# Angle reduction moved into the opening, eleven late modulation sums moved beside the second attention

## The diff under test

The angles' steps are issued one or two at a time between VectorE's other instructions of the opening, in a scratch space inside `proj`; positions and frequencies are loaded earlier, and ScalarE takes the sines at the opening's end. The projection takes 24 late jobs, the second attention the last 11, with one transfer of a job ahead of each store of zeros and a scaling after each odd unit from the eighth on. The first attention sends 21 stores of zeros, the second 11.

```diff
-LATE_FIRST, LATE_SECOND = 20, 15
+LATE_FIRST, LATE_SECOND = 24, 11
...
     def reduce(self, dve):
...
+        step(nc.vector.tensor_copy(self.posf[:], self.posi[:]))
+        yield
+        for t in range(T):
+            step(nc.vector.tensor_scalar(ang[:, t, :], self.freq, self.posf[:, t:t + 1], None, ALU.mult))
+            yield
+        for out, quarter in ((self.cos, 0.25), (self.sin, 0.0)):
...
+            nc.vector.tensor_scalar(out, red, -3.1415925, None, ALU.max).then_inc(self.reduced.sem, 1)
+            yield
...
 # projection_stage
                 late.scale(act, LATE_FIRST // (2 * PIECES))
             late.scale(act, LATE_FIRST - late.scaling)
-            turned.sines(act)
...
-                    if n + 1 == count and t == 0:
-                        turned.reduce(dve)
...
 # attention_stage
+            if late is not None:
+                @block.gpsimd
+                def _(pool):
+                    late.add(pool, LATE_SECOND)
...
                     if u >= 2:
                         copy(u - 2)
+                    if late is not None and u >= H1 and u % 2:
+                        late.scale(act, 1)
...
 # opening_stage
+                turned_by.sines(act)
...
+                dve.wait_ge(*positions_full(32))
                 mean(0)
+                reduce_some(3)
                 mean(1)
+                reduce_some(2)
                 invert(0)
                 mean(2)
+                reduce_some(3)
                 invert(1)
                 mean(3)
+                reduce_some(3)
...
                         pieces.split_low(dve, first + n * PIECES + q)
+                        if n > 1:
+                            reduce_some(2)
...
+                reduce_some(21)
...
 # mla_stages, queries and keys
-                    late.load(sp, LATE_SECOND)
                     pieces.load_ahead(sp, 0)
...
-                    late.add(pool, LATE_SECOND)
...
-                        late.scale(act, (LATE_SECOND + T - 1) // T)
...
-        attention_stage(core, units, QK1 ** -0.5, prepare, aside=lambda sp: aside(sp, range(E // 2)))
+        attention_stage(core, units, QK1 ** -0.5, prepare, aside=lambda sp: aside(sp, range(E - LATE_SECOND)))
...
 # dsa_stages
+        def transfers(sp):
+            for i in range(LATE_SECOND):
+                late.load(sp, 1)
+                aside(sp, range(E - LATE_SECOND + i, E - LATE_SECOND + i + 1))
+
+        attention_stage(core, units, HD ** -0.5, alibi, aside=transfers, late=late)
+        late.close()
```

More of the change, by code:

```diff
@@ L381, with __init__ @@
 class Angles:
-    def __init__(self, core, posi, posf, freq, cos, sin):
+    def __init__(self, core, posi, posf, freq, cos, sin, tmp):
         self.core, self.posi, self.posf, self.freq, self.cos, self.sin = core, posi, posf, freq, cos, sin
@@ L388, in __init__ @@
         n = T * (ROPE // 2)
-        self.tmp = [core.junk[:, 0, i * n:(i + 1) * n].rearrange("p (t h) -> p t h", t=T) for i in range(3)]
+        self.tmp = [tmp[:, i * n:(i + 1) * n].rearrange("p (t h) -> p t h", t=T) for i in range(3)]
     def reduce(self, dve):
@@ L393, in reduce, with projection_stage @@
         step = self.core.step("angle_step", dve, chains)
-        step(nc.vector.tensor_copy(self.posf[:], self.posi[:]))
-        angles(self.core, step, self.posf, self.freq, self.cos, self.sin, self.tmp)
-        dve.sem_inc(self.reduced.sem, 1)
+        magic = 1.5 * 2.0 ** 23
+        c1 = 6.28125
+        c2 = float(np.float32(np.round((2 * np.pi - c1) * 2 ** 21) / 2 ** 21))
+        c3 = float(np.float32(2 * np.pi - c1 - c2))
+        ang, turns, red = self.tmp
+        step(nc.vector.tensor_copy(self.posf[:], self.posi[:]))
+        yield
[3 more added lines that the diff above has]
+        for out, quarter in ((self.cos, 0.25), (self.sin, 0.0)):
+            step(nc.vector.tensor_scalar(turns, ang, 1.0 / (2 * np.pi), quarter, ALU.mult, ALU.add))
+            yield
+            step(nc.vector.tensor_scalar(turns, turns, magic, None, ALU.add))
+            yield
+            step(nc.vector.tensor_scalar(turns, turns, magic, None, ALU.subtract))
+            yield
+            step(nc.vector.scalar_tensor_tensor(out=red, in0=turns, scalar=-c1, in1=ang, op0=ALU.mult, op1=ALU.add))
+            yield
+            step(nc.vector.scalar_tensor_tensor(out=red, in0=turns, scalar=-c2, in1=red, op0=ALU.mult, op1=ALU.add))
+            yield
+            step(nc.vector.scalar_tensor_tensor(out=red, in0=turns, scalar=-c3, in1=red, op0=ALU.mult, op1=ALU.add))
+            yield
+            step(nc.vector.tensor_scalar(red, red, quarter * 2 * np.pi, 3.1415925, ALU.add, ALU.min))
+            yield
+            nc.vector.tensor_scalar(out, red, -3.1415925, None, ALU.max).then_inc(self.reduced.sem, 1)
+            yield
         close(chains)
     def sines(self, act):
-        act.wait_ge(*self.reduced(1))
+        act.wait_ge(*self.reduced(2))
         self.core.nc.scalar.activation(self.cos, self.cos, ACT.Sin)
         self.core.nc.scalar.activation(self.sin, self.sin, ACT.Sin)
-        self.reduced.passed(1)
-def projection_stage(core, pieces, hT, xT, cols, widths, proj, late, turned):
+        self.reduced.passed(2)
+def projection_stage(core, pieces, hT, xT, cols, widths, proj, late):
     nc = core.nc
@@ L595, in residual_stage @@
     close(chains)
[L598 to L617, removed]
 def rotate(nc, step, dst, src, cos, sin, tmp, heads, half):
@@ L640, in warm_up, with attention_stage @@
         core.nc.tensor.matmul(core.psum[:, 7, :], core.ident[:], core.mask[:], start=True, stop=True)
-def attention_stage(core, units, scale, prepare=None, warm=False, aside=None):
+def attention_stage(core, units, scale, prepare=None, warm=False, aside=None, late=None):
     nc = core.nc
@@ L794, in turn_stage, with opening_stage @@
     taken_d.passed(n // 2)
-def opening_stage(core, pieces, x, diag, xT, cols, silu_c, posi, late, W):
+def opening_stage(core, pieces, x, diag, xT, cols, silu_c, posi, late, turned_by, W):
     nc, stats = core.nc, core.stats
     raw, wide, product, taken = core.event("silu_c"), core.event("c_wide"), core.event("product"), core.event("product_taken")
-    c_full, ident_full, rows_full, others_full = core.event("c_full"), core.event("ident_full"), core.event("b_rows_full"), core.event("others_full")
+    c_full, ident_full, rows_full, others_full, positions_full = core.event("c_full"), core.event("ident_full"), core.event("b_rows_full"), core.event("others_full"), core.event("positions_full")
     x_full = [core.event(f"x_full{t}") for t in range(T)]
@@ L838, in _ @@
                 act.dma_start(core.ident[:], W["ident"]).then_inc(ident_full.sem, 16)
+                act.dma_start(posi[:], W["pos_cols"]).then_inc(positions_full.sem, 16)
+                act.dma_start(core.freq1[:], W["freq1"]).then_inc(positions_full.sem, 16)
                 act.dma_start(b_rows[:], W["b_ada"][0, 0:2 * D].rearrange("(n m) -> n m", m=BANK)).then_inc(rows_full.sem, 16)
                 act.dma_start(gain[:], W["g_pre_mix"]).then_inc(rows_full.sem, 16)
-                act.dma_start(posi[:], W["pos_cols"]).then_inc(others_full.sem, 16)
                 act.dma_start(core.mask[:, S - P:S], W["causal"]).then_inc(others_full.sem, 16)
-                act.dma_start(core.freq1[:], W["freq1"]).then_inc(others_full.sem, 16)
                 def square(t):
@@ L878, in _ @@
                 late.first_rows(act, W)
-                act.wait_ge(*others_full(48))
+                turned_by.sines(act)
+                act.wait_ge(*others_full(16))
             @block.vector
@@ L911, in _, with reduce_some @@
                 nc.vector.tensor_tensor(rows[1][:], b_rows[:], rows[0][:], ALU.subtract).then_inc(row_low.sem, 1)
+                reducing = turned_by.reduce(dve)
+                def reduce_some(n):
+                    for _ in range(n):
+                        next(reducing, None)
+                dve.wait_ge(*positions_full(32))
                 mean(0)
+                reduce_some(3)
                 mean(1)
+                reduce_some(2)
                 invert(0)
                 mean(2)
+                reduce_some(3)
                 invert(1)
                 mean(3)
+                reduce_some(3)
                 invert(2)
@@ L992, in opening_stage @@
     raw.passed(4); wide.passed(3); product.passed(count); taken.passed(count); row_high.passed(1); row_low.passed(1); picked.passed(1)
-    c_full.passed(16); ident_full.passed(16); rows_full.passed(32); others_full.passed(48)
+    c_full.passed(16); ident_full.passed(16); rows_full.passed(32); others_full.passed(16); positions_full.passed(32)
     for s in x_full:
@@ L1085, in load, with mla_stages @@
         sp.dma_start(self.wkv[:], W["w_kv_b"][0]).then_inc(self.weights_full.sem, 16)
-def mla_stages(core, proj, y, hT, cos, sin, latent, prepare, aside, late, pieces):
+def mla_stages(core, proj, y, hT, cos, sin, latent, prepare, aside, pieces):
     nc, stats = core.nc, core.stats
```

(19 more changed lines are left out.)

## What the kernel has to compute

```python
cond = jax.nn.silu(c)
mod = cond @ w_ada[l] + b_ada[l]
sh1, sc1, gt1, sh2, sc2, gt2 = [m[:, None, :] for m in jnp.split(mod, 6, axis=-1)]
h = rms_norm(x, g_pre_mix[l]) * (1.0 + sc1) + sh1
proj = h @ w_in[l]
y_mla = mla_attention(c_q, c_kv, k_rope, positions, ...)    # rope(): cos and sin of pos * freqs
y_dsa = dsa_attention(q_d, k_d, v_d, q_idx, k_idx, w_idx, positions)
mix = jnp.concatenate([y_mla, y_dsa], axis=-1) @ w_o[l]
x = x + gt1 * rms_norm(mix, g_post_mix[l])
h2 = rms_norm(x, g_pre_ffn[l]) * (1.0 + sc2) + sh2
ffn = moe_ffn(h2, ...)
x = x + gt2 * rms_norm(ffn, g_post_ffn[l])
```

## Where the time went without the edit

| | |
|---|---|
| median of three runs | 3215.28 us (3213.18 to 3215.5) |
| the profiled execution | 3210.79 us, span 3209.0 us |
| TensorE, VectorE, ScalarE, GpSimd busy | 2891.6, 2179.8, 1628.0, 179.7 us |

### Profiler output for the unedited kernel

One profiled execution on the slowest core, in us unless ns is written; L12 is line 12 of the kernel. 1 busy time (PEld: TensorE's weight loads), 2 busy tenths in 40 slices (PEclk: granted clock), 3 DMA queues, 4 the chain that ended last, 5 costly groups with the idle time before them and its releaser, 6 DMA issues. The chain is left out here.

```text
span 3209.0 us, 40964 instructions
## 1 busy us (share of the span) xinstructions
PE 2891.6 (90%) x13449; PEld 2290.4 (71%) x13449; DVE 2179.8 (68%) x3059; ACT 1628.0 (51%) x2117; POOL 179.7 (6%) x137
## 2 busy tenths in 40 slices
PE   8758896389999999999999598899999998899998
PEld 6535574378888888888887375578888765588887
DVE  5759544489999999999998654645444465554454
ACT  6333322278888888888886334433222334342232
POOL 2440000200000000000000300000000000000000
PEclk9766567699999999999999699999999999999999
DMA  7348622389999999999998421123332320133222
GB/s 268 117 152 287 242 77 112 117 333 381 384 391 389 375 390 390 382 382 390 391 381 326 170 79 53 52 87 99 99 99 85 124 61 27 58 114 98 82 96 92
DMA packets 292798, 660.39 MB, mean 206 GB/s; under 512 B 21850, under 2 KB 146538, under 8 KB 292676
## 3 DMA queue, kind: packets, MB, share of 16 engines
q1 hardware_dynamic: 275890, 603.45, 51.2%
q0 software_dynamic: 10816, 37.11, 3.1%
q10 hardware_dynamic: 5970, 18.21, 1.4%
HBM read 583.12 MB, written 75.58 MB: 205 GB/s over the span
## 5 line engine op out<-in xcount | busy, mean ns | idle before, releaser
L1507 DVE TENSOR_TENSOR weights_low<-pieces,weights_high 128x1024 fp32r<-128x1024 f32 x768 | 891.6, 1226 | 72.4 <-ACT weights_high L1500 63.0
L1500 ACT ACTIVATE weights_high<-pieces 128x1024 fp32r<-128x1024 f32 x768 | 804.7, 1061 | 202.5 <-PE banks L378 201.8
L376 PE MATMUL banks<-weights_high,xT_high 128*128 128x512 f32 x1024 | 403.0, 394 | 1.3 <-DVE weights_low L1507 1.3
L377 PE MATMUL banks<-weights_low,xT_high 128*128 128x512 f32 x1024 | 399.6, 390 | 0.0
L378 PE MATMUL banks<-weights_high,xT_low 128*128 128x512 f32 x1024 | 399.4, 390 | 0.0
L2122 ACT ACTIVATE weights_high<-pieces 128x1024 fp32r<-128x1024 f32 x192 | 200.8, 1053 | 323.1 <-DMA pieces<-in_w_up 249.6
L2126 DVE TENSOR_TENSOR weights_low<-pieces,weights_high 128x1024 fp32r<-128x1024 f32 x192 | 233.6, 1223 | 128.4 <-ACT weights_high L2122 127.4
L376 PE MATMUL banks<-hT_high,weights_high 128*128 128x512 f32 x704 | 282.3, 401 | 2.8 <-DVE hT_low L3148 2.8
L377 PE MATMUL banks<-hT_low,weights_high 128*128 128x512 f32 x704 | 274.7, 390 | 0.0
L378 PE MATMUL banks<-hT_high,weights_low 128*128 128x512 f32 x704 | 274.5, 390 | 0.0
L376 PEld LDWEIGHTS banks<-weights_high,xT_high 128*128 128x128 f32 x1024 | 192.8, 188 | 52.9 <-issue 13.6
(11 more groups left out here) (448 smaller groups left out, 4677.0 us busy)
## 6 DMA issues: line engine op xcount, KB each, us to landing
pieces<-in_w_mlp SPq DMA_DIRECT2D x768, 512.0 KB, 7.5
expert_out<-mask SPq DMA_DIRECT2D x32, 1536.0 KB, 15.2
pieces<-in_w_up SPq DMA_DIRECT2D x64, 512.0 KB, 3.9
pieces<-in_w_down SPq DMA_DIRECT2D x64, 512.0 KB, 3.4
pieces<-in_w_in SPq DMA_DIRECT2D x56, 512.0 KB, 4.8
pieces<-in_w_ada SPq DMA_DIRECT2D x48, 512.0 KB, 4.4
expert_out<-y ACTq DMA_DIRECT2D x32, 512.0 KB, 7.5
pieces<-in_w_out SPq DMA_DIRECT2D x16, 512.0 KB, 4.8
```

Of the source, the lines that this page charges most:

```text
L376: nc.tensor.matmul(out, a[0], b[0], start=start, stop=False)
L377: nc.tensor.matmul(out, a[0], b[1], start=False, stop=False)
L1500: self.core.nc.scalar.activation(self.hi[:, c % E_PARTS, :], self.raw[:, c % E_RAW, :], ACT.Copy).then_inc(self.high.sem, 1)
L1507: self.core.nc.vector.tensor_tensor(self.lo[:, c % E_PARTS, :], self.raw[:, c % E_RAW, :], self.hi[:, c % E_PARTS, :], ALU.subtract).then_ ...
```

## A guess before measuring

The prediction took each stage of the first 450 us to end with its slowest engine, at closing barriers. Terms: 3215.3 + 0.5 - 5 - 11 + 3 = 3202.8 us; predicted 3203 us, range 3194 to 3211.

## On the chip

New time over old: 0.9972, so close to no change.

The changed kernel takes 3205.17 us (median of six runs, 3198.33 to 3207.77) against 3215.39 us for the kernel before (six runs, 3212.65 to 3218.2): a ratio of 0.9972, 95% interval 0.9962 to 0.9982. That is 10.2 us less by the medians, and 9.0 us by the ratio.

The account below looks back on a forecast made before the run.

Parts of the forecast that it names:

- -5 us in the projection: Input projection: ends about a microsecond after TensorE, some 8 us earlier, less 3 us for delayed weight splits; net 5 us less.
- -11 us in the queries and keys: Stage making queries and keys: with no sums left, shorter tile periods and a shorter rotation; net 11 us less.
- +3 us in the second attention: Second attention: eleven sums of 2.4 us, mostly hidden in VectorE's 30.1 us of waits for TensorE; 3 us charged.
- +0.5 us in the opening: Opening: the angles, moved where GpSimd is idle, should be nearly free; 0.5 us allowed.
- 4 us from the rotation ahead of the first tile: Queries and keys: the rotation ahead of the first tile should shorten by about 4 us.
- tile periods of 11 us: Queries and keys: undisturbed, all three periods between first copies of a tile were expected at about 11 us.
- the charge of 3 us for a third scaling: Input projection: three late scalings between two weight splits instead of two may delay splits and cost TensorE 3 us.
- 8 us saved by taking the angles away: Input projection: without the angles it ends about a microsecond after TensorE, some 8 us earlier.
- the 27 counted in the forecast: Opening: the angles counted as 27 steps of about 0.2 us in gaps.
- The forecast's worst case: Every sum holds VectorE's small attention steps for its full 2.4 us (26 us) while late scalings stall the projection: about 3217 us.

## Looking back

### Why the prediction came out: the total held, two of its four terms did not

The forecast was 3203 us, from -5 us in the projection, -11 us in the queries and keys, +3 us in the second attention and +0.5 us in the opening. The measured time is 3205.17 us against 3215.39 us before (ratio 0.9972, 0.9962 to 0.9982).

**The main cause.** The gain is the stage that makes queries and keys: 63.29 us before, 51.28 us after. GpSimd's late sums stood there and held up VectorE's short steps on the path between TensorE's products and its transposes. With the angles moved but the sums left in that stage it took 63.69 us and the kernel 3209.03 us, hardly faster (ratio 0.999, 0.998 to 1.0). With the sums moved and the angles left in place it took 51.46 us, and the kernel showed the whole ratio of 0.9972. With fifteen plain GpSimd additions put back, and no scaling or transfer with them, it took 68.48 us and the kernel 3224.17 us. The forecast of 11 us was good: 12 us. It expected 4 us from the rotation ahead of the first tile and the rest from tile periods of 11 us. The first copy came 5.40 us earlier after the stage's start, the three periods and the end of the stage gave the other 6.61 us, and the periods were 11.57, 10.91 and 12.27 us.

The timelines of the rotation, in which VectorE turns the keys by the angles, show the hold-up, GpSimd's first and then VectorE's. Before:

```profile
173.11 9.65 POOL L1058 TENSOR_TENSOR mod<-mod,pieces 128x1024 f32<-128x1024 f32 x4 [43.79 <-ACT pieces L1044]
```

```profile
175.65 2.31 DVE L626 TENSOR_TENSOR rotate_tmp<-proj,mod 128x16 f32<-128x16 f32 x1
177.88 0.16 DVE L627 TENSOR_TENSOR rotate_tmp<-proj,mod 128x16 f32<-128x16 f32 x1
178.08 2.30 DVE L629 TENSOR_TENSOR rotate_tmp<-proj,mod 128x16 f32<-128x16 f32 x1
```

After:

```profile
176.53 0.18 DVE L626 TENSOR_TENSOR rotate_tmp<-proj,mod 128x16 f32<-128x16 f32 x1 [1.06 <-PEq L771]
176.62 0.17 DVE L627 TENSOR_TENSOR rotate_tmp<-proj,mod 128x16 f32<-128x16 f32 x1
```

A step of 0.17 us took 2.3 us when a sum of 2.4 us ran beside it. The Trainium skill, "SBUF — State Buffer", section "Who interferes with whom", says that a VectorE instruction with two SBUF inputs contends with a GpSimd instruction that reads SBUF, and calls the port pair that they share an exclusive lock. The trace agrees: such steps waited out a sum (2.3 us), while with the fifteen additions running, the step with one input in PSUM kept its 0.21 us.

**Where it failed: the projection.** The step that failed is the charge of 3 us for a third scaling between two splits of the weights (on ScalarE, which makes the high half of each piece), set against 8 us saved by taking the angles away. The 8 us were there only with 20 jobs, and only in part: the forecast let the stage end with TensorE, but with the angles alone moved it became 4.88 us shorter, held by GpSimd's twentieth sum at 129.53 us. The trace before already showed that sum's end at 129.32 us (121.99 + 7.33). With 24 jobs TensorE's last matmul moved from 125.84 to 138.80 us, a cost of 13 us instead of 3, of which 9.56 us is the later start of the last split on ScalarE, 0.93 us a slower low half on VectorE and about 2.5 us TensorE's lower clock (granted 0.50 for 5.5 us after it had waited), and the stage became 4.47 us longer. Each scaling waits for a transfer into a ring place that GpSimd must have released, so three of them take ScalarE about 8 us (the last two splits start at 107.96 and 116.45 us), and TensorE waits for the split behind them. Putting two scalings back between splits brought TensorE's last matmul to 125.67 us, but then GpSimd ended at 138.82 us and the kernel took 3206.4 us: the four added jobs cost the same through either engine (86.88 and 87.15 us, with 20 jobs and the angles away 77.53 us). That second limit was not in the forecast, though the trace before gave it: four more sums of 2.4 us behind 129.32 us end at about 139 us, an estimate.

**The angles in the opening.** Nearly free, as forecast: the opening took 53.28 us against 52.61 us before, and 52.47 to 52.80 us in the other three kernels that have the angles there. They are 21 steps, not the 27 counted in the forecast, and the four products took 1.00 us there instead of 9.87 us. But the move brought nothing to this change, because with 24 jobs VectorE has idle time in the projection: left there, the angles ended at about 133.8 us and VectorE still waited 3.41 us for TensorE.

**The second attention.** The charge of 3 us was too high. Units (one head on one tile of 128 tokens) fell up to 1.7 us behind during a sum and had caught up in the end: the lead of 9.34 us ahead of the first sum was 9.34 us at the last unit. VectorE had 24.8 us of waits for TensorE left there. The late scalings on ScalarE fell into its waits as well (for VectorE's maxima 58.9 us before, 47.8 us after). The 2.03 us by which the stage was shorter came ahead of the first sum (the lead grew from 7.31 us at the stage's start to 9.34 us at unit 8), and are not credited to the change: with the same late jobs in it the stage took 113.99 us in the kernel with the fifteen additions and 113.49 us in the one with two scalings between splits. The plainest comparison is at one granted clock, 0.51 over the whole stage: 113.98 us in the kernel before and 113.99 us with the late jobs in it and the additions in the stage ahead. Five of the stage's sixteen stores of zeros had moved to the first attention as well; no run separates the two. The first attention took the stores at no cost, 99.70 us against 99.69 us.

The total came near because these errors cancel in part, which is luck: the projection missed by 9.5 us on one side, and the attention by 3 to 5 us and the queries and keys by 1 us on the other. The forecast's worst case, 3217 us with eleven sums held in full, does not follow from its own terms: 26 us in place of 3 us gives 3225.8 us before any stall of the projection. No such hold-up came. Why the granted clock near 2,600 us was 0.96 in two profiled executions and 0.91 or 0.92 in the other four stays open.

### What to carry to other kernels

Short VectorE steps with both inputs in SBUF can wait out a whole GpSimd instruction that runs beside them; under the fifteen additions every second step of the keys' rotation did. Steps with a single SBUF tile as input were not safe either: two of the angles' steps in the projection before took 2.28 and 2.43 us beside sums, and 0.20 us without. So put GpSimd's background work beside a stage where VectorE waits for another engine, and away from one where such steps lie on the path. When more background jobs are put into a stage, price each engine that a job passes through: here the transfer ring, ScalarE's order and GpSimd's total all set an end of their own, and mending one left another at the same place. A gain that two moves share isn't counted twice: idle time that one move makes can swallow what the other was to save.

### What the runs showed of the hardware that was not expected

Under back-to-back sums of GpSimd, VectorE's steps with two SBUF inputs went in pairs, 1.85 us and 0.16 us, one pair for each sum: two got through between two sums and the next one waited. A sum with one tile as both inputs took 1.97 us, one with two different tiles 2.41 us (9.65 us for four in the kernel before).

The same second attention with the same late jobs took 108.75, 111.95, 113.49 and 113.99 us in four profiled executions, at granted clocks of 0.55, 0.53, 0.52 and 0.51 over the stage. The granted clock from 400 to 440 us was 0.50 in the kernel after, the lower of TensorE's two levels, and 0.63 with the late jobs alone moved, where TensorE was partly at the higher (windows, after first):

```profile
400.00:440.00 40.00, 39.16 (x140) 29.39 (x140) 16.33 (x48) 13.21 (x26) 7.06 (x3) 0.50 0.31 114
```

```profile
400.00:440.00 40.00, 35.86 (x152) 26.24 (x150) 18.68 (x52) 15.08 (x31) 7.04 (x3) 0.63 0.31 111
```

So 2 to 5 us of one stage go with the clock that an execution is granted there, up to half of what this change is worth. What decided it was not tried.
